# Hybrid encoder block on eight cores: the last block's gate steps ahead of the own queries' taps

**Profile.** One profiled execution on the slowest core, in us unless ns is written; L12 is line 12 of the kernel. 1 busy time (PEld: TensorE's weight loads), 2 busy tenths in 40 slices (PEclk: granted clock), 3 DMA queues, 4 the chain that ended last, 5 costly groups with the idle time before them and its releaser, 6 DMA issues. The chain is left out here.

```text
span 702.8 us, 12071 instructions; the slowest of 8 cores (697.1 to 702.8 us)
## 1 busy us (share of the span) xinstructions
PE 657.4 (94%) x4652; PEld 610.5 (87%) x4652; DVE 366.2 (52%) x743; ACT 362.0 (52%) x641; POOL 365.5 (52%) x317
## 2 busy tenths in 40 slices
PE   4997999999999869999998999889999999999995
PEld 3887798898889858798888888789999999999995
DVE  4558572563343471267624766296555555332343
ACT  5567555546416531324114776366666666454562
POOL 3754005005004356254221651495998888899882
PEclk9999999999999979999999999799999999999997
DMA  7663105400002343213856940563776666676551
GB/s 165 183 161 74 32 20 118 104 1 1 1 0 66 85 115 96 85 56 92 220 141 200 243 145 1 144 186 108 190 198 188 186 183 181 173 196 193 146 151 60
DMA packets 124289, 85.89 MB, mean 122 GB/s; under 512 B 3524, under 2 KB 116036, under 8 KB 123716
## 3 DMA queue, kind: packets, MB, share of 16 engines
q1 hardware_dynamic: 124232, 85.12, 45.4%
HBM read 80.12 MB, written 4.98 MB: 121 GB/s over the span
## 5 line engine op out<-in xcount | busy, mean ns | idle before, releaser
L156 POOL TENSOR_TENSOR w_lo<-w_raw,w_hi 128x512 fp32r<-128x512 f32 (+1 forms) x216 | 261.4, 1243 | 137.1 <-ACT w_hi L149 137.1
L149 ACT ACTIVATE w_hi<-w_raw 128x1024 fp32r<-128x1024 f32 (+1 forms) x108 | 106.6, 989 | 81.4 <-PE inp_pF L78 50.1
L76 PE MATMUL rest_pF<-rest_x_hi,w_hi 128*128 128x258 f32 (+1 forms) x416 | 118.7, 285 | 3.6 <-DVE rest_x_lo L1962 2.4
L78 PE MATMUL rest_pF<-rest_x_hi,w_lo 128*128 128x258 f32 (+1 forms) x416 | 117.2, 282 | 0.0
L77 PE MATMUL rest_pF<-rest_x_lo,w_hi 128*128 128x258 f32 (+1 forms) x416 | 117.1, 282 | 0.0
L1256 POOL TENSOR_TENSOR all_mixed<-all_mixed 128x512 f32<-128x512 f32 x28 | 41.7, 1491 | 103.2 <-ACT all_mixed L690 103.2
L76 PEld LDWEIGHTS rest_pF<-rest_x_hi,w_hi 128*128 128x128 f32 x416 | 78.5, 189 | 4.8 <-DVE rest_x_lo L1962 2.8
L77 PEld LDWEIGHTS rest_pF<-rest_x_lo,w_hi 128*128 128x128 f32 x416 | 78.9, 190 | 0.1
L78 PEld LDWEIGHTS rest_pF<-rest_x_hi,w_lo 128*128 128x128 f32 x416 | 78.7, 189 | 0.0
L959 DVE SCALAR_TENSOR_TENSOR inp_conv<-all_z_room,all_consts,inp_conv 128x512 f32<-128x512 f32 (+1 forms) x48 | 44.9, 936 | 15.4 <-ACT inp_conv L723 14.2
L76 PE MATMUL rest_pF<-rest_act_hi,w_hi 128*128 128x256 f32 x176 | 48.6, 276 | 0.0
(11 more groups left out here) (322 smaller groups left out, 1810.5 us busy)
## 6 DMA issues: line engine op xcount, KB each, us to landing
w_raw<-w_ffn_up SPq DMA_DIRECT2D x44, 512.0 KB, 5.2
w_raw<-w_in SPq DMA_DIRECT2D x20, 512.0 KB, 5.0
all_early<-xT SPq DMA_DIRECT2D x32, 256.0 KB, 5.0
w_raw<-w_ffn_down SPq DMA_DIRECT2D x16, 512.0 KB, 4.9
w_raw<-w_out SPq DMA_DIRECT2D x8, 512.0 KB, 7.3
w_raw<-w_ple_gate SPq DMA_DIRECT2D x8, 512.0 KB, 4.1
zA<-inp_stage SPq DMA_DIRECT2D x8, 416.0 KB, 5.6
w_raw<-w_ffn_down SPq DMA_DIRECT2D x8, 384.0 KB, 4.3
```

The lines of the kernel that those rows point to most:

```text
L76: nc.tensor.matmul(out, w_hi(k), x_hi(k), start=start and k == 0, stop=False)
L78: last = nc.tensor.matmul(out, w_lo(k), x_hi(k), start=False, stop=stop and k == kt - 1)
L149: self.nc.scalar.activation(self.slot(0, n)[:, 0:kt, :], self.raw[:, n % RAW, 0:kt, :], ACT.Copy).then_inc(self.upper, 1)
L156: self.nc.gpsimd.tensor_tensor(self.slot(1, n)[:, ks, :], self.raw[:, n % RAW, ks, :], f32(self.slot(0, n)[:, ks, :]), ALU.subtract).then_ ...
```

**Timings so far.**

| | before |
|---|---|
| measured time, median of 3 | 702.57 us (702.49 to 703.02) |
| the profiled execution | 704.49 us, its slowest core's span 702.8 us |
| spans of the eight cores | 697.1 to 702.8 us |
| TensorE busy | 657.4 us (94%) |
| VectorE, ScalarE, GpSimd busy | 366.2, 362.0, 365.5 us (52% each) |
| granted TensorE clock, 239 to 243 us | 0.63 |
| granted TensorE clock, 249 to 254 us | 0.66 |
| granted TensorE clock, 254 to 261 us | 0.72 |
| granted TensorE clock, 261 to 266 us | 0.71 |
| granted TensorE clock, 266 to 282 us | 1.00 |

**Computes.**

```python
a = rmsnorm(h, g_mix[i])
z = a @ w_in[i]
qk = jax.nn.silu(causal_dwconv(z[..., M_Q:M_V], w_qk_conv[i], b_qk_conv[i]))
mi = z[..., M_I:M_F] + b_igate[i]
mf = z[..., M_F:A_Q] + b_fgate[i]
...
# mlstm_chunkwise, one step over a chunk
b = jnp.cumsum(fb, axis=-1)                    # fb = log_sigmoid(mf)
g = bL[..., None] - b + ib
m_new = jnp.maximum(bL + m, jnp.max(g, axis=-1))
wj = jnp.exp(g - m_new[..., None])
decay = jnp.exp(bL + m - m_new)
C_new = decay[..., None, None] * C + jnp.einsum('bhs,bhsv,bhsk->bhvk', wj, vb, kb)
...
h = h + concat(mh, ah) @ w_out[i]              # then ConvGLU, a gated projection, a last norm
```

**Patch.** VectorE does a panel's gate step first and the taps of the panel before it after that; the last taps follow the emptying of panel 4. ScalarE does the first taps of the panels without their silus, the weights' exponential at panel 3, and the four silus at panels 4 and 5. The state products and `keep_state` with `own_rows` come one panel later. The taps go into `q_own` itself, with no buffers of two, and the own rows lie in `W` and `least_den`, no longer in `z_room`. The first load of keys into the shared rooms waits for the silus instead of the turned columns.

```diff
+        W_flat = W[:].rearrange("p s i t -> p (s i t)")
+        lf_row, i_row, b_own, u_own = (W_flat[0:H, n * TAIL:(n + 1) * TAIL] for n in range(4))
+        m_own = least_den[:].rearrange("p h t -> p (h t)")[0:H, 0:TAIL]
...
-        lf_row, i_row, b_own, u_own, m_own = (z_room[0:H, n * TAIL:(n + 1) * TAIL] for n in range(5))
...
-            sp.wait_ge(cols_turned, 1)
+            sp.wait_ge(silu_done, K_FILLS + H)
             landed(sp, N_K)
             pairs.load_keys(sp, 0)
...
                     if n == N_A:
                         turn_rows()
+                    if n == N_A + 1:
                         state(BLOCKS - 1)
...
-                    src, out, ch = z_pad[:, h, 1:1 + Q], conv[:, h % 2, 0:Q], h
+                    src, out, ch = z_pad[:, h, 1:1 + Q], q_own[:, h, :], h
...
-                    nc.scalar.activation(q_own[:, h, :], conv[:, h % 2, 0:Q], ACT.Silu).then_inc(silu_done, 1)
+                    nc.scalar.activation(q_own[:, h, :], q_own[:, h, :], ACT.Silu).then_inc(silu_done, 1)
...
             for n in range(OUT):
+                if n == N_A - 1:
+                    weights_of(BLOCKS - 1)
                 if RAW <= n + AHEAD < OUT:
                     ring.round_up(act, n + AHEAD)
                 if n < N_A:
-                    h = n - N_Q
-                    tap(K_FILLS + h)
-                    silu(K_FILLS + h)
-                if n == N_A:
-                    weights_of(BLOCKS - 1)
+                    tap(K_FILLS + n - N_Q)
+                elif n < N_A + 2:
+                    silu(K_FILLS + 2 * (n - N_A))
+                    silu(K_FILLS + 2 * (n - N_A) + 1)
...
-                out, src, ch = (k_buffer(n), 0, H + h) if n < K_FILLS else (conv[:, h % 2, 0:Q], 1, h)
+                out, src, ch = (k_buffer(n), 0, H + h) if n < K_FILLS else (q_own[:, h, :], 1, h)
...
                     empty(n, 0, z_pad[:, h, 0:Q + PRE + 1])
-                    other_taps(K_FILLS + h)
                     if h == 0:
                         forgets_of(BLOCKS - 1)
...
                     if h == 3:
                         exponents_of(BLOCKS - 1)
+                    if h:
+                        other_taps(K_FILLS + h - 1)
...
                     if n == N_A:
+                        other_taps(K_FILLS + H - 1)
+                    if n == N_A + 1:
                         keep_state(BLOCKS - 1)
                         own_rows()
```

**Predicted.** TensorE, busy 94% of the span, was taken as the bound. About 3.4 us, 2.5 us and 2 to 4 us of clock gave some 10 us at the state; 7.5 us reaching the end gave 695.0 us, range 691.0 to 700.0.

**Effect.** The edit saved 0.81% of the run time.

The changed kernel takes 696.87 us (696.65 to 697.44) against 702.57 us (702.49 to 703.02) for the kernel before. The ratio is 0.9919, with an interval of 0.9906 to 0.9931, so about 5.7 us come off. Executions in which one die ran at a lower clock are left out of all ratios here; where a run had some, the time given is the range of the others.

What follows compares the result with a forecast made beforehand.

Steps and rivals of the forecast that it cites:

- a group of taps of 3.06 us ahead of each gate step: On VectorE, each short gate step stands behind its panel's own-query taps, 3.06 us, making log-forget values and diagonal late.
- TensorE ahead by some 10 us at the state: By TensorE alone, with waits removed or hidden and clock given back, the state would end some 10 us sooner.
- gate waits: TensorE's waits for log-forget values (1.8 us) and diagonal of maxima (1.6 us) go almost whole, about 3.4 us.
- the state's wait: TensorE's 3.2 us wait ahead of the state products: one more panel's fill before the state hides perhaps 2.5 us.
- 2 to 4 us of clock: TensorE's granted clock, 0.63 to 0.72 in the stretches behind these waits, gives back another 2 to 4 us.
- The stores of staged panels let only about 8 us of it through: VectorE reaches the head stage's turned columns after an emptying that waits for a staged panel's store; stores move up about 8 us.
- The step on the rounding: The rounding that starts the chain of stores waits for the last silus, until about 257.5 us, against 265.28 us before.
- what the longer wait costs: TensorE waits some 3 us for the columns, against 1.5 us, with almost no waits behind; most gain reaches the end.
- The state one panel on: Letting one more panel's fill run before the state products hides perhaps 2.5 us of TensorE's wait there.

**Why the prediction was right, and what was off.**

**The main cause.** The kernel became faster because the gate steps of the last block no longer stand behind the own queries' taps on VectorE, as was forecast: with the steps, taps and silus moved and the state left at its panel, the kernel took 695.62 us (ratio 0.9885), as good as the whole change with 696.87 us (0.9919). In the trace, TensorE's waits for the log-forget values (1.8 us), the maxima and the diagonal of maxima (0.7 and 1.6 us) came down to 0.3 us together, and the granted clock between 239 and 266 us rose from 0.63 to 0.72 in most stretches to 1.00. One reading was too high: the prediction put a group of taps of 3.06 us ahead of each gate step, but ahead of the log-forget values it was 1.53 us.

**TensorE ahead by some 10 us at the state: right, and a little low.** The prediction added up 3.4 us of gate waits, 2.5 us of the state's wait and 2 to 4 us of clock, which is 7.9 to 9.9 us. TensorE turned the own rows at 262.56 us where it had at 274.26 us, 11.7 us sooner. Its waits up to there fell from 8.2 to 2.1 us, at the state alone from 3.7 to 1.1 us, and what is left, over 5 us, is put down to the clock by difference.

**The stores of staged panels let only about 8 us of it through: right.** The columns came at 272.75 us instead of 281.62 us, 8.9 us sooner. So TensorE's wait for them had to grow by the difference, 11.7 - 8.9 = 2.8 us, and it did, from 1.5 to 4.3 us. That the stores hold the columns was then shown: with each store put one weight load earlier in the queue, and nothing else, the changed kernel took 689.81 us (0.9805), the wait for the columns vanished, and the clock stayed at 1.00 from 236 to 300 us on all cores. The same edit on the kernel before brought only 0.3%, and on the change without the state's move nothing (0.9891 against 0.9885). So the change is worth 11.5 us where the stores are out of the way, and 5.7 us as made.

**The step on the rounding was only half right.** The prediction began the chain of stores at ScalarE's rounding of panel 9, held by the last silus until about 257.5 us. It came at 255.87 us, against 265.28 us before; but with the last two silus put behind this rounding the columns came only 1.4 us sooner, and the time was 696.2 us, the same. What sets the store is mostly its place in the queue: it went out at 267.58 us, though its panel had been emptied at 262.85 us, behind a weight load that waited for GpSimd's split of panel 10, and that split stands behind the masks on GpSimd. What the masks alone cost no run shows.

**The term that was mis-sized: what the longer wait costs.** The prediction let TensorE wait some 3 us for the columns and sent the rest to the end. The wait was 4.3 us, and the granted clock behind it was 0.50 to 0.54 from 272 to 282 us; before, a wait of 1.5 us had brought 0.55 to 0.59 from 284 to 288 us. The first rows spread from the columns came 8.9 us sooner (273.06 against 281.92 us), the next group, one fill later, only 6.4 us sooner (282.27 against 288.64 us). The 2.5 us between them are the price of the clock, and they have no term in the forecast of 7.5 us. Over all eight cores of the two profiled executions the means are 9.0 and 6.1 us, close to the 5.7 us by which the measured times differ. (The spans of the two profiled executions themselves differ by 7.6 us; the one of before took 704.49 us, nearly 2 us above its median.) The Trainium skill, "TensorE: Matmul & The Clock Gate", section "What's actually happening", says that the clock is gated by how busy the engine has been; the trace agrees, with 0.50 after the 4.3 us of idleness.

**The state one panel on was counted as a gain, and as made it was none.** It was to hide some 2.5 us, and at the state it did (3.7 against 1.1 us). Alone on the kernel before it brought 0.68% (0.9932); on top of the moved gate steps it brought nothing (0.9919 with it, 0.9906 to 0.9931, against 0.9885 without, 0.9858 to 0.9911), because TensorE only came to the wait for the columns sooner: 4.3 us with it, 0.5 us without. With the stores ahead the same move is worth some 6 us (0.9805 against 0.9891; the intervals leave 3 to 9 us).

No run takes the new room of the own rows, or the other wait of the first load of keys, by itself; what they bring alone is open.

**What to carry to other kernels.**

When waits are taken from the bounding engine, find the next thing that it will wait for and follow that back through the queues: here a store that was ready stood 4.7 us behind a load that was not, and moving it by one place gave some 8 us on top of the change's 5.7 us, though only 2.2 us without the change. TensorE, which arrived early at a fixed point, paid twice here, with 4.3 us of waiting and with some 9 us at half clock after it. Two parts that shorten the same path before such a point are to be measured alone and together, since their gains do not add up.

**What was not expected of the hardware.**

The same three taps of 258 columns took 1.51 us (at 243.05 us) and 4.38 us (at 237.59 us) in one execution. In the second case GpSimd was splitting panels all the while; in the first it stood still. Its own timeline:

```profile
237.53 5.58 POOL L156 TENSOR_TENSOR w_lo<-w_raw,w_hi 128x512 fp32r<-128x512 f32 x4 [5.50 <-ACT w_hi L149]
246.71 8.00 POOL L156 TENSOR_TENSOR w_lo<-w_raw,w_hi 128x512 fp32r<-128x512 f32 x6 [3.60 <-ACT w_hi L149]
```

It was idle from 243.1 to 246.7 us. The weighing of the values also grew, from 3.02 to 4.16 us. GpSimd was splitting beside it in both kernels, but before it stopped at 259.51 us, ahead of the last of the four products; two of the four took about 1.35 us and two 0.28 us, where after three took 1.35 to 1.38 us. The Trainium skill, "SBUF — State Buffer", section "Who interferes with whom", says that a VectorE instruction with two inputs in SBUF contends with a GpSimd instruction that reads SBUF; the trace agrees, with a factor of 2.9 on these taps. The change did not make the taps slower in all, though: three of their four groups had met a splitting before as well (3.06 or 3.07 us each), and the four together took 10.72 us before and 10.55 us after. Which VectorE instructions were slow here went by what GpSimd did beside them.
